# Ten of 24 adaLN chunks move from TensorE in attention to VectorE in the projections

**Trace summary.** The page is one execution under the profiler, slowest core; times in us unless marked ns, Lnnn a source line. Parts: engine busy times, 40 slices in busy tenths (PEclk is TensorE's granted clock), DMA queues, the critical chain, the costliest instruction groups (busy, mean ns, idle before and its releaser), DMA issues.

```text
span 750.6 us, 11255 instructions; the slowest of 8 cores (732.2 to 750.6 us)
## 1 busy us (share of the span) xinstructions
PE 636.6 (85%) x4116; PEld 478.0 (64%) x4116; DVE 417.8 (56%) x972; ACT 342.4 (46%) x712; POOL 170.4 (23%) x225
## 2 busy tenths in 40 slices
PE   4999999989999999999999899999989977133333
PEld 4997756768965779998657799886866733000000
DVE  3566743754656585454644766864582424744445
ACT  3556765525478344545674355877342221200001
POOL 0107035120023230010242200825030000743320
PEclk9999999999999999999999999999878876555555
DMA  7869298678769438688894397784889895799995
GB/s 204 230 177 267 83 226 223 188 204 238 232 196 274 140 111 283 218 175 266 250 264 155 91 265 236 246 240 152 281 263 289 290 294 209 231 338 341 341 336 212
DMA packets 51703, 173.71 MB, mean 231 GB/s; under 512 B 5904, under 2 KB 14384, under 8 KB 43712
## 3 DMA queue, kind: packets, MB, share of 16 engines
q1 hardware_dynamic: 43696, 129.57, 57.9%
q0 software_dynamic: 7952, 43.42, 18.3%
HBM read 172.79 MB, written 0.17 MB: 230 GB/s over the span
## 4 chain that ended last, share of the span: by engine, by line
PE 67%; DMA 17%; DVE 6%; ACT 3%; issue 3%; POOL 2%; SPq 1%; POOLq 0%; DVEq 0%; ACTq 0%
PE banks L917 13%; PE banks L919 13%; PE banks L918 13%; DMA arena<-experts,raw 11%; DMA raw<-stream 6%; PE banks L1318 5%; PE banks L1062 4%; PE banks L1144 3%; PE banks L1125 3%; PE banks L1092 3%; PE banks L985 2%; PE banks L1046 2%; PE banks L1077 2%; POOL arena L870 2%; ACT w_hi L1495 1%
## 5 line engine op out<-in xcount | busy, mean ns | idle before, releaser
L1811 DVE TENSOR_TENSOR w_lo<-raw,w_hi 128x1024 fp32r<-128x1024 f32 (+2 forms) x137 | 159.2, 1172 | 135.5 <-ACT w_hi L1495 133.0
L1495 ACT ACTIVATE w_hi<-raw 128x1024 fp32r<-128x1024 f32 (+2 forms) x142 | 141.7, 1006 | 139.2 <-DMA raw<-stream 66.2
L917 PE MATMUL banks<-w_hi,xT_hi 128*128 128x512 f32 (+2 forms) x388 | 149.4, 385 | 5.5 <-ACT arena L1541 2.6
L919 PE MATMUL banks<-w_hi,xT_lo 128*128 128x512 f32 (+2 forms) x388 | 148.4, 382 | 0.0
L918 PE MATMUL banks<-w_lo,xT_hi 128*128 128x512 f32 (+2 forms) x388 | 148.2, 382 | 0.0
L1318 PE MATMUL banks<-arena,raw 128*32 128x256 f32 (+2 forms) x448 | 46.1, 533 | 73.8 <-DVE raw L2344 67.7
L917 PEld LDWEIGHTS banks<-w_hi,xT_hi 128*128 128x128 f32 x388 | 74.4, 192 | 19.2 <-DVE w_lo L1811 3.4
L919 PEld LDWEIGHTS banks<-w_hi,xT_lo 128*128 128x128 f32 x388 | 74.3, 191 | 11.6
L918 PEld LDWEIGHTS banks<-w_lo,xT_hi 128*128 128x128 f32 x388 | 74.5, 192 | 11.1
L1318 PEld LDWEIGHTS banks<-arena,raw 128*32 128x32 f32 x448 | 12.7, 137 | 106.8 <-DVE raw L2344 92.8
L870 POOL DMA_INDIRECT arena<-experts,raw x36 | 40.8, 1134 | 117.1 <-DVE raw L2323 76.8
(11 more groups left out here) (246 smaller groups left out, 984.3 us busy)
## 6 DMA issues: line engine op xcount, KB each, us to landing
raw<-stream SPq DMA_DIRECT2D x106, 512.0 KB, 6.0
arena<-tail SPq DMA_DIRECT2D x28, 1024.0 KB, 11.5
arena<-ada_in SPq DMA_DIRECT2D x96, 256.0 KB, 5.1
raw<-stream SPq DMA_DIRECT2D x32, 424.0 KB, 5.7
arena<-ln_in POOLq DMA_DIRECT2D x4, 1024.0 KB, 7.3
arena<-x_spill POOLq DMA_DIRECT2D x2, 1024.0 KB, 18.0
raw<-stream SPq DMA_DIRECT2D x6, 256.0 KB, 5.2
arena<-x_in SPq DMA_DIRECT2D x2, 512.0 KB, 8.0
```

The source lines that it names most:

```text
L917: pe.matmul(out, stationary[0], moving[0], start=first, stop=False, **k)
L919: return pe.matmul(out, stationary[1], moving[0], start=False, stop=last, **k)
L1495: act.activation(part(w_hi[:, s]), part(half_raw(s)), ACT.Copy).then_inc(piece_hi, 1)
L1811: dve.tensor_tensor(part(w_lo[:, s]), part(half_raw(s)), part(w_hi[:, s].bitcast(F32)), ALU.subtract).then_inc(piece_lo, 1)
```

**Old kernel.**

- median of 3 runs: 749.58 us (747.83 to 753.79)
- profiled execution, its time / span of its slowest core: 752.42 us / 750.6 us
- TensorE, VectorE, ScalarE, GpSimd busy: 85%, 56%, 46%, 23%
- the chain that ended last: TensorE 67%, DMA 17%, VectorE 6%, ScalarE 3%
- adaLN matmuls (line 1062) on that chain: 4%
- adaLN loads: 96 of 256 KB: 5.1 us from issue to landing
- weight pieces: 106 of 512 KB: 6.0 us from issue to landing
- DMA over the span: 231 GB/s

**Computes.**

```python
def _fox_branch(x, w_in, b_f, w_out):        # layer 3; layer 2 is _swa_branch, layers 1 and 4 _mla_branch
    h = x @ w_in                              # the "projections"
    ...
    o = _dense_causal(q, k, v, FOX_HEAD_DIM ** -0.5, cum).reshape(B, S, W)   # the "attention"
    return (o * jax.nn.silu(gate)) @ w_out

def second_block(x, c, w_ada, b_ada, ...):
    c_act = jax.nn.silu(c)                    # (1, 1024)
    for l in range(DEPTH_2):
        mod = c_act @ w_ada[l] + b_ada[l]     # (1, 1024) @ (1024, 6144)
        shift1, scale1, gate1, shift2, scale2, gate2 = jnp.split(mod, 6, axis=-1)
        h = modulate(x, norm_mix_g[l], shift1, scale1)
        ...
```

**Modification.** The first four chunks of layer 2's group and the first six of layer 3's are no longer multiplied by TensorE. After the split of a weight piece VectorE takes one 128x512 part of a chunk, scales each row by its value of `c_act` and adds it to a running sum in SBUF (`add_part`, 16 and 24 operations). In attention TensorE multiplies the remaining chunks, and in the last step it multiplies the running sum by ones into the same bank. So layer 2 has five steps where it had eight, and layer 3 has three. GpSimd issues the loads of the moved chunks; SyncE issues the others after the pieces of the projections, the first one of layers 2 and 3 too. The two semaphores of the last gate turns of layer 2 become one, with counts to match. The core of the diff:

```diff
...
 
 ADA_LAYERS = DEPTH - 1
 ADA_UNITS = 6 * D // COLS // ADA_LAYERS
-ADA_STEPS = dict(mla=(2, 4, 6, 8, 10, 12, 14, 17), swa=(0, 2, 4, 6, 8, 10, 12, 17), fox=(0, 2, 4, 6, 8, 10, 12, 17))
+ADA_STEPS = dict(mla=(2, 4, 6, 8, 10, 12, 14, 17), swa=(2, 6, 10, 14, 17), fox=(5, 10, 17))
+
+ADA_SPREAD = (0, 4, 6)
 
 
 CHUNK_ORDER = dict(swa=((6, 10), (4, 6), (0, 4)), fox=((8, 10), (0, 8), (12, 16), (10, 12)))
...
         forget = cut(10240, 3, S)[0:HEADS]
 
         ada_rows = cut(30976, COLS)
+
+        def ada_sum(l):
+
+            return cut(17408 if layers[l]["kind"] == "swa" else 4096, ADA_UNITS, COLS)
 
         def ada_place(n):
             odd = cut(26624 if layers[n // KD]["kind"] == "mla" else 19488, ADA_UNITS, COLS)
...
         scores_full, scores_taken, max_ready = sem("scores_full"), sem("scores_taken"), sem("max_ready")
         probs_ready, probsT_full, probsT_ready = sem("probs_ready"), sem("probsT_full"), sem("probsT_ready")
         sums_inverted, gates_weighed = sem("sums_inverted"), sem("gates_weighed")
         last_turned, last_copied = sem("last_turned"), sem("last_copied")
         pair_full, tile_taken, tile_hi, tile_lo = sem("pair_full"), sem("tile_taken"), sem("tile_hi"), sem("tile_lo")
         f_abs, f_exp, f_ready = sem("f_abs"), sem("f_exp"), sem("f_ready")
         f_stored, f_spread, f_masked = sem("f_stored"), sem("f_spread"), sem("f_masked")
         c_loaded, mod_stored, mod_loaded = sem("c_loaded"), sem("mod_stored"), sem("mod_loaded")
         bada_loaded, ada_used, ada_taken = sem("bada_loaded"), sem("ada_used"), sem("ada_taken")
+        ada_added, ada_summed = sem("ada_added"), sem("ada_summed")
+
+        def used_count(l, k):
+
+            return ADA_UNITS * (sum(KD - n for n in ADA_SPREAD[:l]) + k - ADA_SPREAD[l])
+
+        def added_count(l, k):
+
+            return ADA_UNITS * (sum(ADA_SPREAD[:l]) + k)
         ada_landed = [[sem(f"ada_landed{place}_{j}") for j in range(ADA_UNITS)] for place in range(2)]
+        spread_landed = [sem(f"spread_landed{place}") for place in range(2)]
         c_silu, h_ready = sem("c_silu"), sem("h_ready")
         eps_ready = sem("eps_ready")
         wf_split = sem("wf_split")
...
         POOL_SPLITS = [*POOL_PIECES.values(), *(n for pieces in OPENING_SPLITS.values() for n in pieces)]
         LAST_SPLITS = range(layers[-1]["out"][-1].pieces_done + 1, layers[-1]["out"][-1].pieces_done + 3)
 
+        def load_ada(eng, n):
+
+            for j in range(ADA_UNITS):
+                if n >= 2:
+                    l, k = divmod(n - 2, KD)
+                    if k < ADA_SPREAD[l]:
+                        eng.wait_ge(ada_added, added_count(l, k) + j + 1)
+                    else:
+                        eng.wait_ge(ada_used, used_count(l, k) + j + 1)
+                eng.dma_start(ada_place(n)[:, j], ada_in[KD * (ADA_UNITS * (n // KD) + j) + n % KD]).then_inc(
+                    spread_landed[n % 2] if n % KD < ADA_SPREAD[n // KD] else ada_landed[n % 2][j], 16)
+
         @block.sync
         def _(sp):
             sp.dma_start(kept[:, :], table_in[:, 0:KEPT_W]).then_inc(kept_loaded, 16)
...
 
             def ada_weights():
                 nonlocal summed
-                for j in range(ADA_UNITS):
-                    if summed >= 2:
-                        sp.wait_ge(ada_used, ADA_UNITS * (summed - 2) + j + 1)
-                    source = ada_in[KD * (ADA_UNITS * (summed // KD) + j) + summed % KD]
-                    sp.dma_start(ada_place(summed)[:, j], source).then_inc(ada_landed[summed % 2][j], 16)
+                load_ada(sp, summed)
                 summed += 1
 
             def tail_chunk(n):
...
                         x_block(1)
                     if split == layers[0]["kv_up"][-1].pieces_done:
                         sp.dma_start(arena[:, REST:REST + TABLE_W - KEPT_W], table_in[:, KEPT_W:]).then_inc(tables_loaded, 16)
-                    if j == (L["chunks"] - 1 if L["l"] == 0 else L["chunks"] // 2) and L["l"] < ADA_LAYERS:
+                    if L["l"] == 0 and j == L["chunks"] - 1:
                         ada_weights()
                     if j == L["chunks"] // 2 and L["l"] == ADA_LAYERS:
-                        sp.wait_ge(ada_used, ADA_UNITS * KD * ADA_LAYERS)
+                        sp.wait_ge(ada_used, used_count(ADA_LAYERS - 1, KD))
                         tail_chunk(0)
 
                 if L["l"] < ADA_LAYERS:
...
                         sp.wait_ge(q_roped, L["l"] // 3 + 1)
                     else:
                         sp.wait_ge(tile_lo, KD * L["l"])
-                    for _ in range(1, KD):
+                        summed = KD * L["l"] + ADA_SPREAD[L["l"]]
+                    for _ in range(1 if L["l"] == 0 else ADA_SPREAD[L["l"]], KD):
                         ada_weights()
                 late_pieces = [(n, half) for n in out_chunks[RING // PK:] for half in range(2)]
                 if L["l"] == DEPTH - 1:
...
                     for j in range(ADA_UNITS):
                         n = ADA_UNITS * l + j
                         load(ada_rows[32 * j:32 * (j + 1)], bada_in[0, n * COLS:(n + 1) * COLS].partition_broadcast(32), bada_loaded)
+                if l in (1, 2):
+                    for k in range(4):
+                        load_ada(pool, KD * l + k)
                 if layers[l]["kind"] == "fox":
 
                     sums = x_spill[0:2].rearrange("a b n -> (a b n)")
...
                     spread = sums.rearrange("(h t) -> h t", t=S).partition_broadcast(P)
                     for part, block in ((1, 0), (2, 1)):
                         load(forget_mask[:, :, part], spread[:, :, block * P:(block + 1) * P], f_spread)
+                    for k in range(4, ADA_SPREAD[l]):
+                        load_ada(pool, KD * l + k)
                 if layers[l]["kind"] == "mla":
                     pool.wait_ge(kept_loaded, 16)
                     pool.wait_ge(k_roped, l // 3 + 1)
...
 
             heads_done = [0]
 
-            summed = [0]
-
-            def ada_step(k):
-
-                n = summed[0]
-                bank = layers[n // KD]["ada_bank"]
+            def ada_step(l, step):
+
+                bank, k = layers[l]["ada_bank"], ADA_SPREAD[l] + step
+                n = KD * l + k
                 if n == 0:
                     pe.wait_ge(c_silu, 1)
                 for j in range(ADA_UNITS):
-                    pe.wait_ge(ada_landed[n % 2][j], 16 * (n // 2 + 1))
-                    pe.matmul(banks[32 * j:32 * (j + 1), bank], c_col[:, k:k + 1].broadcast_to([P, 32]),
-                              ada_place(n)[:, j], start=(k == 0), stop=(k == KD - 1),
-                              tile_position=(0, 32 * j), skip_group_check=True).then_inc(ada_used, 1)
-                summed[0] += 1
+                    if k < KD:
+                        pe.wait_ge(ada_landed[n % 2][j], 16 * ((n - sum(ADA_SPREAD[:l + 1])) // 2 + 1))
+                        pe.matmul(banks[32 * j:32 * (j + 1), bank], c_col[:, k:k + 1].broadcast_to([P, 32]),
+                                  ada_place(n)[:, j], start=(step == 0), stop=(ADA_SPREAD[l] == 0 and k == KD - 1),
+                                  tile_position=(0, 32 * j), skip_group_check=True).then_inc(ada_used, 1)
+                    else:
+                        pe.wait_ge(ada_added, added_count(l, ADA_SPREAD[l] - 1) + j + 1)
+                        pe.matmul(banks[32 * j:32 * (j + 1), bank], const("ones")[:, 0:32], ada_sum(l)[:, j], start=False, stop=True,
+                                  tile_position=(0, 32 * j), skip_group_check=True).then_inc(ada_summed, 1)
 
             def pair_scores(h, q, k, third):
 
...
                     if ada and i == ada[0]:
                         wait_put(pe, late[:1])
                     if i == 0 and i in ada:
-                        ada_step(0)
+                        ada_step(l, 0)
                     if third is not None and i >= 3:
                         if i % 2 and i + 1 < HEADS:
                             pair_scores(i + 1, q, k, third)
                     elif i != 1 and max(i + 1, 2) < HEADS:
                         scores(max(i + 1, 2), q, k)
                     if i and i in ada:
-                        ada_step(ada.index(i))
+                        ada_step(l, ada.index(i))
                     if 1 <= i <= HEADS:
                         turn_probs(i - 1)
                     if i == HEADS + 1 and behind == 1:
...
                 dve.tensor_tensor(part(w_lo[:, s]), part(half_raw(s)), part(w_hi[:, s].bitcast(F32)),
                                   ALU.subtract).then_inc(piece_lo, 1)
 
+            added = [0]
+            spread = [()]
+
+            def add_part(l):
+
+                k, j = divmod(added[0] - added_count(l, 0), ADA_UNITS)
+                n = KD * l + k
+                place, total = ada_place(n)[:, j], ada_sum(l)[:, j]
+                dve.wait_ge(spread_landed[n % 2], 16 * ADA_UNITS * ((sum(ADA_SPREAD[:l]) + k) // 2 + 1))
```

(38 more changed lines are left out.)

**Forecast.** The prediction took TensorE to set the pace where the change acts, with ScalarE's softmax chain the next limit in attention. It summed 749.6 - 6 (shorter attention) + 1.5 (load stalls) to 745 us, range 739 to 752.

**After the run.** The kernel now needs 3.3% more time.

The changed kernel takes 774.38 us (median of four runs, 773.08 to 776.17), the kernel before 749.09 us on the same chip; the ratio is 1.0332, 95% interval 1.0290 to 1.0374. That is 25 us slower, where 745 us were predicted, with 739 to 752 as the range. Ratios compare fast executions alone, while a median is over all, of which a few in some runs were slow. The profiled execution has spans of 751.0 to 774.4 us on its eight cores; the slowest is core 7.

The account below looks back on a forecast made before the run.

Parts of the forecast that it names:

- TensorE's work leaves attention: Attention of layers 2 and 3: 9.3 us of TensorE's adaLN steps go, about two thirds, 6 us, come back.
- ScalarE's softmax would be the next limit: In attention, ScalarE's softmax chain becomes the next limit, so only 6 of 9.3 us come back.
- the stage of layer 4 that was to show TensorE partly idle: Layer 4's attention, without adaLN steps: ScalarE busy 8.29 of 10 us, TensorE said to be partly idle.
- VectorE's additions fit: Projections of layers 2 and 3: 40 operations of 0.69 us, about 28 us, fit beside the weight splits.
- 1.5 us for stalls by the loads: Projections of layers 2 and 3: about 70 GB/s more on each makes weight pieces land later, charged 1.5 us.
- another stage had reached 323 GB/s: The fourth layer's attention ran DMA at 323 GB/s, so some 285 GB/s in the projections was held to fit.
- The ring of four pieces covers a delay: In the projections, four weight pieces of the ring cover a delay of VectorE's additions; no separate size given.
- The way to the other side: Projections: full DMA, VectorE waits hold back splits and TensorE, 6 us lost in each, 756 us; slower by over 1%: 0.14.

**Why the prediction was wrong.**

The prediction had 745 us, and the kernel takes 774 us. Point by point:

**TensorE's work leaves attention: right.** The forecast was that 9.3 us of TensorE's steps go and 6 us of them come back, since ScalarE's softmax would be the next limit. TensorE's busy time on the row fell by 10.3 us, attention became 3.1 us (layer 2) and 4.3 us (layer 3) shorter on the median core, and with the ten chunks neither loaded nor added the kernel took 738.7 us where the kernel before took 746.3 us (ratio 0.9905). The reason given for the part that does not come back is not shown. In layer 3's attention ScalarE is busy for 7.21 of 8 us, but TensorE for 7.65 us; and the stage of layer 4 that was to show TensorE partly idle had it busy for 9.76 of 10 us.

**VectorE's additions fit: right.** The forecast was 28 us of additional work beside the splits, at no cost. The operations measure 483 ns (8) and 746 ns (32), 27.7 us. With additions of the same size on data already in SBUF, and no loads, the kernel took 741.5 us, ratio 0.9911. That is the same as without them (0.9905).

**1.5 us for stalls by the loads: this step failed.** The forecast spread the moved bytes over the whole of each projection, came to a mean of 285 GB/s, and took that for room, since another stage had reached 323 GB/s. Measured, the term is 32.3 us: the projections of layers 2 and 3 became 9.3 and 23.0 us longer (medians of eight cores). Two things were wrong. The loads do not spread over the stage. GpSimd issues eight of them, 2 MB, in 4.3 us at the opening of each of the two layers, behind a 1 MB load, and in layer 3 eight once more behind the forget gate's 2 MB. And the rate of another stage was no measure of the room: the DMA engines were full at less than 323 GB/s. The 12 us in which TensorE stood in layer 2 have a DMA share of 0.95 at 274 GB/s. The rows of the kernel before said so too: 0.75 of the engines at 220 GB/s would be, scaled by the rate, an estimated 0.97 at 285 GB/s.

Around the stall of layer 2 the packets of GpSimd's and SyncE's queues shared the engines: from 172 to 176 us they took 0.52 and 0.48 of the engines' time, from 164 to 168 us 0.80 and 0.13 (core 7). The Trainium skill, "DMA: Bandwidth & Descriptors", section "Queues, rings and completion order", says that each DMA engine takes the queues it has work for in turn, packet by packet. The trace agrees: the adaLN loads are served beside the weight pieces and not behind them. They landed after 10.8 us. With VectorE's waits taken out, weight pieces issued in the first 35 us of layer 3 landed after 10.7 us, 5.6 us before the change.

**The ring of four pieces covers a delay: only in part.** VectorE waited 13.4, 10.9 and 21.1 us for three chunks in the slowest core, between two weight splits, so the splits behind them waited too. TensorE stood 10.6, 8.0 and 14.0 us after them. The ring covered 2.8, 2.9 and 7.1 us.

**The way to the other side was named and priced too low.** It had full DMA engines, a wait of VectorE between two splits, and 6 us lost in each projection, 756 us. That is what the trace of the changed kernel shows: from 140 to 440 us the adaLN loads hold 10.3 to 14.5% of the chain of work that ended last on every core, the weight loads at most 2.8%. But the loss was 32 us instead of 12, and the waits were not the whole of the mechanism. When they were taken away alone, two thirds of the slowdown stayed, since the weight pieces were late by the same bursts.

**The main cause** of the slowdown is the place in which the loads are issued: in bursts at the openings of the two layers and behind the forget gate's rows. With the same additions and steps and the same bytes in total, and only the first two chunks of each layer issued before the layer ahead closes and layer 3's fifth ahead of the forget gate's rows, the kernel took 749.9 us, ratio 1.0046 instead of 1.0332. Without any wait of VectorE (the additions read other data), but with the loads where the change puts them, it still took 762.5 us (1.0218); with the earlier loads and no wait, 743.8 us (0.9943). So the place of the loads is worth 2.8 or 2.9 points (per cent of the time before), with the waits or without, and taking the waits away about 1 more. With the earlier loads and no wait, about 0.3 points of the loads' cost are left (0.9943 against 0.9911 without loads, with intervals that overlap); the two projections together take 139.3 us there and 136.3 us without loads.

**What the clock adds.** After the last stall TensorE starts at the lower of its two clocks. The timeline of TensorE in the changed kernel:

```profile
373.30 0.79 PE L950 MATMUL banks<-w_hi,xT_hi 128*128 128x512 f32 x1 [13.99 <-DVE w_lo L1846]
373.89 0.63 PE L951 MATMUL banks<-w_lo,xT_hi 128*128 128x512 f32 x1
374.31 0.63 PE L952 MATMUL banks<-w_hi,xT_lo 128*128 128x512 f32 x1
...
378.48 0.39 PE L950 MATMUL banks<-w_hi,xT_hi 128*128 128x512 f32 x1
378.71 0.39 PE L951 MATMUL banks<-w_lo,xT_hi 128*128 128x512 f32 x1
378.94 0.40 PE L952 MATMUL banks<-w_hi,xT_lo 128*128 128x512 f32 x1
```

Matmuls of 512 columns start 0.42 us apart until about 378.3 us and 0.23 us apart from then on. By these distances, an estimate, those 5 us do the work of about 2.7 us, so this stall costs some 2.3 us more than its idle time. The stretch of the stall has a mean granted clock of 0.58, near the lower of the two levels, 1.2 of 2.4 GHz. The Trainium skill, "TensorE: Matmul & The Clock Gate", section "What's actually happening", says that a clock gate is set by how busy the engine has been recently. The trace agrees, with 0.31 us of work in the 14 us ahead. On the median core TensorE's idle time accounts for 25.7 of the 32.3 us by which the two projections grew; the other 6.6 us fit the lower clock behind the stalls (mean granted clock 0.92 and 0.91 there, 1.00 before).

What stays open: how much is the time of issue and how much the volume. The earlier loads also take about 2 MB out of each of the two projections (25.3 to 23.0 MB in layer 3's), and no run spaces the full volume inside them. At the same 23 MB, layer 3's fifth chunk issued ahead of the forget gate's rows instead of behind them shortens that layer's projections from 101.9 to 96.6 us, so the time of issue alone does count. And without any wait of VectorE that layer's projections took 96.8 us with the loads in the change's places and 88.0 us with the earlier loads, at mean rates of 248 and 252 GB/s; so the mean rate was not what held them up. Open, too, is whether the weight pieces are late because two queues share the engines or because memory serves eight cores at once. No run tells these apart. And each addition waits for all four parts of its chunk; a wait for its own part alone was not tried.

**What to carry to other kernels.**

Moving work to an engine with room moves its loads as well: ask at which microsecond each load is issued, what stands in the queue beside it, and which in-order engine will wait for it. A mean rate over a stage hides a burst; read the DMA share in windows of some 10 us around the place where the loads will go out. And take a wait away without moving its load before blaming the wait, since the same burst can stop the pipeline by another way.

**What was not expected of the hardware.**

The DMA engines were busy for 0.95 to 1.01 of the time at rates from 222 to 348 GB/s: on core 4 of the kernel before, layer 1's attention had 0.98 at 222 GB/s, and layer 3's had 0.99 at 348 GB/s. (A packet counts to the window in which it starts, so a share can pass 1.) The share says that the engines are full, while the rate alone does not. What sets the rate was not tested. The windows of the kernel before (us; busy time of PE, PEld, DVE, ACT, POOL; granted clock, DMA share, GB/s):

```profile
105.00:115.00 10.00, 10.00 (x74) 5.57 (x69) 3.95 (x25) 6.23 (x22) 3.83 (x7) 1.00 0.98 222
...
390.00:398.00 8.00, 6.97 (x57) 4.02 (x59) 3.16 (x16) 6.10 (x21) 3.77 (x7) 1.00 0.99 348
```

Issuing five of the ten chunks some 30 us earlier, with the same bytes and operations in total, made a difference of 2.8 to 2.9 points.
